# One transfer for two blocks of x and their key weights, in a hybrid decoder layer on eight cores

## The chip, the cores and the metric

The program runs on the 8 cores of one Trainium2 chip, four on each die. Every core works on its own 64 of the 512 tokens, and no core waits for another. The metric is the device time of the slowest core, in microseconds (us). Engines are named as in the profile: PE multiplies matrices (PEld loads its weights), DVE is the vector engine, ACT the scalar engine, and SP issues the transfers from the chip's memory (SPq is its sequencer).

## What is computed

The reference is one decoder layer in float32 (batch 1, 512 tokens, width 2048). The part that the change touches is the first: one projection of x gives, among others, the latent queries (512 wide), and the latent keys with the rotary part (256 + 64 = 320 wide).

```python
h = jnp.einsum('bsd,de->bse', x, w_in)
c_q, c_kv, k_r, gate_b, gate_c, x_c = jnp.split(h, IN_SPLITS, axis=-1)
q  = jnp.einsum('bsr,re->bse', rms_norm(c_q, q_norm_g), w_uq)
kv = jnp.einsum('bsr,re->bse', rms_norm(c_kv, kv_norm_g), w_ukv)
...
mixed = jnp.concatenate([attn_out, conv_out], axis=-1)
x = layer_norm(ALPHA * x + mixed @ w_out, ln1_g, ln1_b)
g, u = split(causal_dwconv(x @ w_gate_up, ffn_conv_w))
x = layer_norm(ALPHA * x + (silu(g) * u) @ w_down, ln2_g, ln2_b)
```

A core needs the latent keys of all 512 tokens, but everything else only for its own 64 (and two or four before them). So it multiplies the whole of x by the keys' weights, and from then on only its own rows by all other weights, of which it reads every byte: 197.6 MB a core.

## The kernel before

**Stages.** All weights, and x in the first stages, come through one stream of stages. A stage is one slice of memory of up to 128 x 2048 float32 (1 MB), and it goes through three hands. SP issues its transfer into a ring of 12 slots (`raw`, `RAW`; from the feed-forward part on 14, the two more in `raw_more`). ACT rounds it to a high part in `wh` (L372, `high_of_piece`). DVE subtracts that from the raw slice and leaves the low part in `wl` (L377, `low_of_piece`). PE then makes three products with it, high by high, high by low and low by high (L523, `products`, for most stages; L555 for the latent keys). `wh` and `wl` have four places (`SPLIT`). A slot of `raw` is free once DVE has made the low part (`split_lo`, `wait_free`), a place of `wh`/`wl` once PE has used the stage (`stage_used`). ACT and DVE write out in their code, stage by stage, when the split of the stage four places ahead comes (`after(s)`), between their other work; both run in that order.

**The first eight stages.** Stages 0, 2, 4 and 6 are x, transposed: four blocks of 128 rows by 512 tokens each. Stages 1, 3, 5 and 7 are the keys' weights for the same four blocks, 4 x 320 columns. The first four stages (`EARLY`) come in pieces (`FIRST_CUTS`): block 0, block 1, then blocks 2 and 3 together for stages 0 and 1; halves for stages 2 and 3. SP issues a piece of x and a piece of weights in turn, 14 transfers in all (L464 for pieces, L460 for whole stages), with the small constants behind stage 5. PE goes block by block: 4 groups of 128 tokens by 3 products, 12 matmuls of 320 columns (L555), and adds `stage_used` by two after four blocks. From each x stage ACT and DVE also copy the core's own columns, 4 x 68, into `xth` and `xtl` (L852 `own_high`, L1093 `own_low`), which PE takes for all that follows up to the output projection; a place of an x stage is free only after these copies (`xt_hi`, `xt_lo`, `X_STAGES`).

**What follows.** Stages 8 to 11 are the latent queries' weights, 12 matmuls each (L523). After the split of stage 13 ACT squares the latent keys (L873), moves them, loads a table (L879), splits stage 14, and copies the latent queries out (L885, `cq`). PE, which has gone through stage 12 by then, waits for that copy and transposes it (L572, `turn_cq`). It goes on with six stages' worth of products (x72 in the chain of waits), transposes keys and queries, and comes to L615 (`latent_queries`), which waits for ACT's copies of the queries (L944) that stand in ACT's order behind the split of another stage. After the attention PE makes L665 (`heads_out`); its end (`ov_done`) frees the room on which the two more slots lie, and SP waits for it with all that is behind in its queue. Then come the output projection, the first layer norm (L750 transposes its result), 11 chunks of the feed-forward part, and the second layer norm.

Of the kernel before, what the change touches and what calls it, by code (L numbers as in the profile page):

```python
# [23 lines left out]
P = 128  # L24
# [47 lines left out]
EARLY = 4  # L72
# [12 lines left out]
X_STAGES = (S_KV, S_KV + 2, S_KV + 4, S_KV + 6)  # L85
# [17 lines left out]
FIRST_CUTS = {0: (0, 1, 2, 4), 1: (0, 1, 2, 4), 2: (0, 2, 4), 3: (0, 2, 4)}  # L103
# [69 lines left out]
def hybrid_layer(nc, consts, masks, vectors, positions, x_rows, x_all, w_q, w_kv, w_uq, w_uk, w_uv,  # L173
                 w_mix, w_out, w_gate_up, w_down, kv_gain, ln2_g, ln2_b, out):
    with ExitStack() as ctx:
# [158 lines left out]
        def length(s):  # L334

            return 4 * KV_WIDE if S_KV <= s < S_Q and (s - S_KV) % 2 == 1 else STAGE
# [9 lines left out]
        def pieces_to(s, n=0):  # L346

            first = s // 2 * 2 if s < EARLY else s
            before = sum(len(pieces(q)) for q in range(first) if q not in UNSPLIT)
            return before + (2 * n + s % 2 if s < EARLY else n) + 1  # L350

# [13 lines left out]
        def own_columns(v, s):  # L365

            return v[:, s % SPLIT, :].rearrange("p (k n) -> p k n", n=SEQ)[:, :, 0:XROWS].bitcast(F32)
# [12 lines left out]
        def split_high(s):  # L380
# [5 lines left out]
            if s - SPLIT in X_STAGES:  # L386
                nc.scalar.wait_ge(xt_hi, X_STAGES.index(s - SPLIT) + 1)
# [3 lines left out]
        def split_low(s):  # L391

            if s >= S_END or s in UNSPLIT:
                return
            if s - SPLIT in X_STAGES:
                nc.vector.wait_ge(xt_lo, X_STAGES.index(s - SPLIT) + 1)
            for n in range(len(pieces(s))):
                low_of_piece(s, n)
# [35 lines left out]
        def _(sp):  # L434
# [78 lines left out]
        def _(pe):  # L513
# [31 lines left out]
            for g in range(4):  # L545
                s = S_KV + 2 * g
                xh, xl = (v[:, s % SPLIT, :].rearrange("p (k n) -> p k n", n=SEQ) for v in (wh, wl))
                w3h, w3l = hi_lo(s + 1, KV_WIDE)
                for k in range(4):
                    wait_split(k, s)  # L550
                    wait_split(k, s + 1)
                    for t in range(TT):
                        tok = slice(t * P, (t + 1) * P)
                        for q, (v, w) in enumerate(((xh, w3h), (xh, w3l), (xl, w3h))):
                            last = pe.matmul(bank(B_KV[t])[:, 0:KV_WIDE], v[:, k, tok], w[:, k, :],  # L555
                                             start=(g == 0 and k == 0 and q == 0), stop=(g == 3 and k == 3 and q == 2))
                last.then_inc(stage_used, 2)
# [5 lines left out]
            pe.wait_ge(xt_hi, 4)  # L563
            pe.wait_ge(xt_lo, 4)
# [278 lines left out]
        def _(act):  # L843
# [10 lines left out]
            for s in range(0, EARLY, 2):  # L854
                for n in range(len(pieces(s))):
                    high_of_piece(s, n)
                    high_of_piece(s + 1, n)
            for g in range(EARLY // 2):
                own_high(g)
            for s in range(S_KV, S_KV + 6):  # L860
                after(s)
                if s in (S_KV + 1, S_KV + 3):
                    own_high((s + 3) // 2)
            after(S_KV + 6)
# [681 lines left out]
```

## Time and profile before

| | |
|---|---|
| median of 3 runs | 617.09 us (615.47 to 628.5) |
| profiled execution | 616.95 us |
| its span, slowest core (7) | 615.1 us |
| its spans on the eight cores | 604.9 to 615.1 us |
| PE busy | 568.5 us (92%) |
| DVE busy | 513.8 us (84%) |
| ACT busy | 406.6 us (66%) |
| memory read over the span | 197.64 MB, 322 GB/s |

The span runs from the first to the last instruction of a core; the execution's time has 1.85 us more around it. Busy shares are means over the whole span, and matmuls overlap, so 92% doesn't say that PE is the limit everywhere. Times in the rows below count from the start of the core's own span. The clock is the share of TensorE's full clock of 2.4 GHz that was granted; 0.50 is its lower level, 1.2 GHz.

### The profile page before, as it was taken

Reading aid. Unit: us, or ns where it says so; the run is one execution under the profiler, and the core shown is the slowest. Engines: PE = TensorE matmul, PEld = TensorE weight load, DVE = VectorE, ACT = ScalarE, POOL = GpSimd, SP = SyncE. Lnnn points to the kernel's source line nnn. Section 1 sums busy time; section 2 is a strip of 40 time slices with the busy share of each in tenths; the row PEclk is TensorE's granted clock in tenths of the full one; section 3 lists DMA queues with packets and bytes.
Section 4 is the critical chain, followed back from the end, with each engine's and each line's share of the span. In section 5 each row is a group of like instructions: output and inputs, shape, how many; then the busy total and the mean of one; then the engine's idle time right before and its main releaser. Section 6 shows DMA issues by size and latency. Waiting matters only on the chain.

```text
span 615.1 us, 6568 instructions; the slowest of 8 cores (604.9 to 615.1 us)
## 1 busy us (share of the span) xinstructions
PE 568.5 (92%) x2583; PEld 363.4 (59%) x2583; DVE 513.8 (84%) x459; ACT 406.6 (66%) x332; POOL 0.2 (0%) x4
## 2 busy tenths in 40 slices
PE   7899989999999989999999999998887987988984
PEld 5895656556765555565666666655544555455552
DVE  3687977765768889999998999898887978888796
ACT  3559955645558677787767777667666676666672
POOL 0000000000000000000000000000000000000000
PEclk9899997999999989999999999999999899999998
DMA  8999999999959999999999999999999999999981
GB/s 215 319 339 344 335 336 344 334 345 341 322 177 326 338 339 346 344 339 327 347 340 343 346 336 331 347 340 352 339 338 334 343 344 341 341 334 335 344 295 34
DMA packets 29458, 198.58 MB, mean 323 GB/s; under 512 B 3435, under 2 KB 3948, under 8 KB 6066
## 3 DMA queue, kind: packets, MB, share of 16 engines
q1 hardware_dynamic: 29268, 197.91, 95.1%
q8 instruction: 20, 0.33, 0.2%
q10 hardware_dynamic: 160, 0.26, 0.1%
q14 instruction: 10, 0.08, 0.1%
HBM read 197.64 MB, written 0.52 MB: 322 GB/s over the span
## 4 chain that ended last, share of the span: by engine, by line
PE 44%; DMA 39%; DVE 9%; ACT 4%; issue 2%; SPq 1%; DVEq 0%; ACTq 0%
PE psum L523 33%; DMA raw<-in_w_down 27%; DVE wl L377 7%; DMA raw_more<-in_w_down 5%; DMA raw<-in_w_mix 5%; ACT wh L372 3%; PE psum L821 2%; DMA raw<-in_x_all 2%; PE psum L655 1%; PE psum L631 1%; PE psum L797 1%; PE psum L615 1%; SPq L464 1%; PE psum L632 1%; PE psum L832 1%
## 5 line engine op out<-in xcount | busy, mean ns | idle before, releaser
L377 DVE TENSOR_TENSOR wl<-raw,wh 128x2048 fp32r<-128x2048 f32 (+4 forms) x177 | 373.0, 2124 | 80.9 <-ACT wh L372 80.1
L372 ACT CAST wh<-raw 128x2048 fp32r<-128x2048 f32 (+4 forms) x177 | 311.9, 1778 | 145.2 <-PE psum L523 55.7
L523 PE MATMUL psum<-wh,x1h 128*66 128x512 f32 x352 | 140.5, 399 | 9.5 <-DVE wl L377 7.8
L523 PE MATMUL psum<-wh,x1l 128*66 128x512 f32 x352 | 139.1, 395 | 0.0
L523 PE MATMUL psum<-wl,x1h 128*66 128x512 f32 x352 | 139.1, 395 | 0.0
L523 PEld LDWEIGHTS psum<-wh,x1h 128*66 128x66 f32 x352 | 48.3, 137 | 52.0 <-DVE wl L377 12.0
L821 PE MATMUL psum<-wh,acts 128*128 128x512 f32 x168 | 69.6, 414 | 2.7 <-DVE wl L377 2.7
L523 PEld LDWEIGHTS psum<-wh,x1l 128*66 128x66 f32 x352 | 48.2, 137 | 33.6 <-issue 0.6
L821 PE MATMUL psum<-wl,acts 128*128 128x512 f32 x168 | 67.6, 402 | 0.0
L523 PEld LDWEIGHTS psum<-wl,x1h 128*66 128x66 f32 x352 | 48.3, 137 | 29.7 <-issue 0.6
L523 PE MATMUL psum<-wh,xth 128*66 128x512 f32 (+1 forms) x160 | 64.1, 401 | 0.0
L523 PE MATMUL psum<-wl,xth 128*66 128x512 f32 (+1 forms) x160 | 63.4, 396 | 0.0
L523 PE MATMUL psum<-wh,xtl 128*66 128x512 f32 (+1 forms) x160 | 63.2, 395 | 0.0
L377 DVE TENSOR_TENSOR wl<-raw_more,wh 128x2048 fp32r<-128x2048 f32 x20 | 45.6, 2290 | 7.0 <-ACT wh L372 7.0
L372 ACT CAST wh<-raw_more 128x2048 fp32r<-128x2048 f32 x20 | 38.0, 1906 | 12.1 <-DMA raw_more<-in_w_gate_up 6.7
L821 PEld LDWEIGHTS psum<-wh,acts 128*128 128x128 f32 x168 | 32.7, 195 | 13.0 <-DVE wl L377 5.3
L821 PEld LDWEIGHTS psum<-wl,acts 128*128 128x128 f32 x168 | 32.7, 195 | 6.8 <-issue 0.2
L523 PEld LDWEIGHTS psum<-wh,xtl 128*66 128x66 f32 (+1 forms) x160 | 22.1, 138 | 15.3 <-issue 0.4
L523 PEld LDWEIGHTS psum<-wh,xth 128*66 128x66 f32 (+1 forms) x160 | 22.2, 139 | 14.0 <-issue 0.7
L523 PEld LDWEIGHTS psum<-wl,xth 128*66 128x66 f32 (+1 forms) x160 | 22.2, 139 | 13.8 <-issue 0.2
L555 PE MATMUL psum<-wh 128*128 128x320 f32 x64 | 20.7, 324 | 5.3 <-DVE wl L377 5.3
L770 PE MATMUL psum<-const,gu_sb 66*128 66x66 f32 x88 | 9.6, 231 | 15.2 <-ACT gu_sb L1050 7.9
(179 smaller groups left out, 426.2 us busy)
## 6 DMA issues: line engine op xcount, KB each, us to landing
raw<-in_w_gate_up SPq DMA_DIRECT2D x75, 1024.0 KB, 29.9
raw<-in_w_down SPq DMA_DIRECT2D x38, 1024.0 KB, 32.4
raw<-in_w_mix SPq DMA_DIRECT2D x24, 1024.0 KB, 31.3
raw<-in_w_out SPq DMA_DIRECT2D x14, 1024.0 KB, 17.8
raw_more<-in_w_gate_up SPq DMA_DIRECT2D x13, 1024.0 KB, 32.8
raw_more<-in_w_down SPq DMA_DIRECT2D x5, 1024.0 KB, 29.3
raw<-in_w_q SPq DMA_DIRECT2D x4, 1024.0 KB, 24.3
raw<-in_w_uq SPq DMA_DIRECT2D x3, 1024.0 KB, 32.4
```

The costliest lines, as they stand in the source:

```text
L372: nc.scalar.copy(wh[:, s % SPLIT, a:b], raw_of(s)[:, a:b]).then_inc(split_hi, 1)
L377: nc.vector.tensor_tensor(wl[:, s % SPLIT, a:b], raw_of(s)[:, a:b], wh[:, s % SPLIT, a:b].bitcast(F32), ALU.subtract).then_inc(split_lo, 1)
L464: sp.dma_start(raw_of(s)[:, a:b], source[:, a:b]).then_inc(piece_landed[s][n], 16)
L523: ins = pe.matmul(dst, v(k), w[:, k, :], start=(first and k == 0 and q == 0), stop=(last_ and k == 3 and q == 2))
L555: last = pe.matmul(bank(B_KV[t])[:, 0:KV_WIDE], v[:, k, tok], w[:, k, :], start=(g == 0 and k == 0 and q == 0), stop=(g == 3 and k == 3 an ...
L615: last = pe.matmul(bank(B_QA[r][h // 4])[:, (h % 4) * ROWS:(h % 4 + 1) * ROWS], uk[:, h, r * P:(r + 1) * P], qnt[:, h * ROWS:(h + 1) * ROW ...
L631: pe.matmul(dst, qat[:, r, q], ct[:, r, :], start=(r == 0), stop=False)
L632: pe.matmul(dst, qrt[:, q], krt[:], start=False, stop=False)
L655: last = pe.matmul(bank(B_PV[b % 2])[:, r * Q_MAX:r * Q_MAX + n], ctok[:, t, r * P:(r + 1) * P], pt[:, t, 0:n], start=(t == 0), stop=(t == ...
L770: last = pe.transpose(bank(B_GUT[side])[:, k * ROWS:(k + 1) * ROWS], gu_sb[:, side, k * P:(k + 1) * P], ident[0:ROWS, 0:ROWS])
L797: last = pe.matmul(bank(B_DOWN[n]), a_wide[:, k, :], raw_of(s)[:, k * 512:(k + 1) * 512], start=False, stop=(k == 3))
L821: last = pe.matmul(bank(B_DOWN[n]), acts[:, c % 2, k, :], w[:, k, :], start=(c == 0 and k == 0 and q == 0), stop=(c == CHUNKS - 1 and k == ...
```

## The change

x and the keys' weights are laid out together in memory: for each of the 16 blocks of 128 rows, 512 columns of x and behind them its 320 columns of weights (`KV_UNIT`, 832 columns). A stage of the first eight is now two blocks, 1664 columns. The stages stay eight, the bytes are the same, and the slots, the places and the order of everything from stage 8 on stay as they are.

- The first two stages come in halves of 832 columns, one block each; the other six in one transfer. That makes 10 transfers where there were 14. The constants stand behind the sixth stage.
- ACT and DVE split 832 or 1664 columns at a time, and copy the own columns (2 x 68) of each of the eight stages.
- PE waits once for each block in the first two stages and once for two blocks in the others, and adds `stage_used` by one after two blocks.

```diff
-EARLY = 4
+EARLY = 2
-X_STAGES = (S_KV, S_KV + 2, S_KV + 4, S_KV + 6)
+KV_UNIT = SEQ + KV_WIDE
-FIRST_CUTS = {0: (0, 1, 2, 4), 1: (0, 1, 2, 4), 2: (0, 2, 4), 3: (0, 2, 4)}
+FIRST_CUTS = {s: (0, 2, 4) for s in range(EARLY)}
...
-            return 4 * KV_WIDE if S_KV <= s < S_Q and (s - S_KV) % 2 == 1 else STAGE
+            return 2 * KV_UNIT if S_KV <= s < S_Q else STAGE
...
-            if s - SPLIT in X_STAGES:
-                nc.scalar.wait_ge(xt_hi, X_STAGES.index(s - SPLIT) + 1)
+            if S_KV <= s - SPLIT < S_Q:
+                nc.scalar.wait_ge(xt_hi, s - SPLIT - S_KV + 1)
...
-            for g in range(EARLY // 2):
-                for n in range(len(pieces(S_KV + 2 * g))):
-                    load_piece(S_KV + 2 * g, n, x_all[g])
-                    load_piece(S_KV + 2 * g + 1, n, w_kv[g])
-            for g in range(EARLY // 2, 4):
-                load(S_KV + 2 * g, x_all[g])
-                load(S_KV + 2 * g + 1, w_kv[g])
-                if g == EARLY // 2:
+            for g in range(8):
+                load(S_KV + g, x_kv[g])
+                if g == 5:
                     sp.dma_start(const[:], consts).then_inc(const_landed, 16)
...
-            for g in range(4):
-                s = S_KV + 2 * g
...
-                for k in range(4):
-                    wait_split(k, s)
-                    wait_split(k, s + 1)
+            for s in range(S_KV, S_Q):
+                high, low = units(wh, s), units(wl, s)
+                for k in range(2):
+                    wait_split(2 * k, s)
...
-                last.then_inc(stage_used, 2)
+                last.then_inc(stage_used, 1)
...
-                s = S_KV + 2 * g
+                s = S_KV + g
                 act.wait_ge(split_hi, pieces_to(s, len(pieces(s)) - 1))
-                act.copy(xth[:, 4 * g:4 * g + 4, :], own_columns(wh, s)).then_inc(xt_hi, 1)
...
+                act.copy(xth[:, 2 * g:2 * g + 2, :], own_columns(wh, s)).then_inc(xt_hi, 1)
+            for s in range(SPLIT):
+                split_high(s)
+            for g in range(SPLIT):
                 own_high(g)
...
+            for g in range(8):
+                after(S_KV + g)
+                if g + SPLIT < 8:
+                    own_high(g + SPLIT)
```

DVE's code is changed as ACT's. Its angle steps, which need the constants, stand between the same stages as before.

SP's queue at the start of the program, before the change, from the second halves of stages 2 and 3 on:

```order
L464 DMA raw<-in_x_all 128x1024
L464 DMA raw<-in_w_kv 128x640
L460 DMA raw<-in_x_all 128x2048
L460 DMA raw<-in_w_kv 128x1280
L474 DMA const<-in_consts 128x323
L475 DMA pos<-in_positions 128x5
L460 DMA raw<-in_x_all 128x2048
L460 DMA raw<-in_w_kv 128x1280
L476 DMA vec<-in_vectors 128x324
```

And SP's queue after the change, from its first transfer on:

```order
L466 DMA raw<-in_x_kv 128x832 x4
L462 DMA raw<-in_x_kv 128x1664 x4
L471 DMA const<-in_consts 128x323
L472 DMA pos<-in_positions 128x5
L462 DMA raw<-in_x_kv 128x1664 x2
L473 DMA vec<-in_vectors 128x324
```

The constants keep their place in the stream of bytes, behind three quarters of x and its weights; the transfers around them have become fewer and, in the first two stages, longer.

ACT's order in the same part of the program, before the change, from the last pieces of stages 2 and 3 to the squares of the latent keys (`xth` takes the own columns):

```order
L372 CAST wh<-raw 128x1024
L372 CAST wh<-raw 128x640
L852 CAST xth<-wh 128x272 x2
L372 CAST wh<-raw 128x2048
L372 CAST wh<-raw 128x1280
L852 CAST xth<-wh 128x272
...
L372 CAST wh<-raw 128x2048 x6
L873 ACTIVATE ct,kv_sq<-psum 128x256 x4
```

And ACT's order after the change, from its first split to the same squares:

```order
L374 CAST wh<-raw 128x832 x4
L374 CAST wh<-raw 128x1664 x2
L847 CAST xth<-wh 128x136 x4
L374 CAST wh<-raw 128x1664
L847 CAST xth<-wh 128x136
...
L374 CAST wh<-raw 128x1664
L847 CAST xth<-wh 128x136
L374 CAST wh<-raw 128x2048 x6
L864 ACTIVATE ct,kv_sq<-psum 128x256 x4
```

The splits have the same columns in other portions, the own columns are copied eight times at half the size, and from the six splits of 2048 columns on nothing has moved.

## Rows read from the trace of the kernel before

**Rows 1.** Cores: span and mean granted clock of three.

```profile
core 0: 614.6 us, clock 0.970
...
core 4: 615.1 us, clock 0.971
...
core 7: 615.1 us, clock 0.980
```

**Rows 2.** Page, part 2: what the transfers moved, 40 slices of 15.4 us.

```profile
GB/s 215 319 339 344 335 336 344 334 345 341 322 177 326 338 339 346 344 339 327 347 340 343 346 336 331 347 340 352 339 338 334 343 344 341 341 334 335 344 295 34
```

**Rows 3.** Chain that ended last, core 7: start, us, what; to 176 us.

```profile
21.43 29.07 DMA raw<-in_w_mix
50.57 1.92 ACT wh L372
...
57.81 0.57 ACT res L885
...
58.89 16.67 PE psum L523 x72
...
89.06 1.95 issue
91.01 6.00 PE psum L615 x32
97.02 6.51 PE psum L523 x24
...
172.47 3.52 PE psum L665 x32
```

**Rows 4.** Waits of SP's queue: engine, line, releaser, total, times, longest.

```profile
SPq L460 <- PE psum L665: 9.2, 1, 9.2
```

**Rows 5.** Waits from 360 to 600 us, core 7.

```profile
ACT wh L372 <- DMA raw<-in_w_gate_up: 30.5, 29, 1.8
```

**Rows 6.** Stretches, core 7: PE, PEld, DVE, ACT, POOL busy; clock, DMA share, GB/s.

```profile
2.00:4.00 2.00, 2.00 (x6) 1.57 (x5) 0.00 (x0) 0.02 (x1) 0.00 (x0) 1.00 0.72 76
4.00:6.00 2.00, 2.00 (x6) 1.52 (x6) 0.00 (x0) 0.00 (x0) 0.00 (x0) 1.00 0.84 120
6.00:8.00 2.00, 1.88 (x7) 1.17 (x5) 0.47 (x1) 0.98 (x2) 0.00 (x0) 1.00 0.99 223
...
28.00:30.00 2.00, 2.00 (x8) 2.00 (x9) 1.83 (x6) 0.93 (x1) 0.00 (x0) 0.50 0.99 357
...
592.00:595.00 3.00, 2.76 (x9) 1.46 (x9) 2.93 (x5) 0.61 (x2) 0.00 (x0) 1.00 0.98 390
```

**Rows 7.** The same stretches of core 0.

```profile
2.00:4.00 2.00, 2.00 (x6) 1.57 (x5) 0.00 (x0) 0.02 (x1) 0.00 (x0) 1.00 0.81 109
4.00:6.00 2.00, 2.00 (x6) 1.52 (x6) 0.00 (x0) 0.37 (x1) 0.00 (x0) 1.00 0.92 276
6.00:8.00 2.00, 2.00 (x8) 1.59 (x7) 1.09 (x2) 0.69 (x2) 0.00 (x0) 1.00 0.99 336
```

**Rows 8.** Page, part 5: the first of a block's three products for the latent keys.

```profile
L555 PE MATMUL psum<-wh 128*128 128x320 f32 x64 | 20.7, 324 | 5.3 <-DVE wl L377 5.3
```

**Rows 9.** Timeline of PE, core 7: the first matmuls after the latent keys.

```profile
43.44 0.69 PE L562 MATMUL psum<-kvg,ones_row 1*128 1x256 f32 x2
```

**Rows 10.** Timeline of ACT, core 7: first splits, one copy of own columns.

```profile
6.88 0.98 ACT L372 CAST wh<-raw 128x512 fp32r<-128x512 f32 x2 [4.86 <-DMA raw<-in_x_all]
...
25.43 0.41 ACT L852 CAST xth<-wh 128x272 fp32r<-128x272 f32 x1
```

**Rows 11.** Waits from 0 to 65 us, core 7.

```profile
ACT wh L372 <- DMA raw<-in_x_all: 15.5, 7, 4.9
```

**Rows 12.** Chain of core 2, which doesn't wait before L615.

```profile
88.11 3.52 PE psum L615 x32
91.63 5.56 PE psum L523 x24
```

**Rows 13.** Ten microseconds of core 4, at and behind L615.

```profile
91.00:101.00 10.00, 9.86 (x40) 8.53 (x41) 8.32 (x8) 5.56 (x7) 0.00 (x0) 0.52 1.00 332
```

More of the change, by code:

```diff
@@ L346, in pieces_to @@
         def pieces_to(s, n=0):
-            first = s // 2 * 2 if s < EARLY else s
-            before = sum(len(pieces(q)) for q in range(first) if q not in UNSPLIT)
-            return before + (2 * n + s % 2 if s < EARLY else n) + 1
+            return sum(len(pieces(q)) for q in range(s) if q not in UNSPLIT) + n + 1
         def landed(s, n):
@@ L543, in _ @@
                 pe.matmul(bank(B_ACC[0]), zeros[:, 0:P], zeros, start=True, stop=True)
[L545 to L551 removed]
+            for s in range(S_KV, S_Q):
+                high, low = units(wh, s), units(wl, s)
+                for k in range(2):
+                    wait_split(2 * k, s)
                     for t in range(TT):
                         tok = slice(t * P, (t + 1) * P)
[L554 to L557 removed]
+                        for q, (v, w) in enumerate(((high, high), (high, low), (low, high))):
+                            last = pe.matmul(bank(B_KV[t])[:, 0:KV_WIDE], v[:, k, tok], w[:, k, SEQ:KV_UNIT],
+                                             start=(s == S_KV and k == 0 and q == 0),
+                                             stop=(s == S_Q - 1 and k == 1 and q == 2))
+                last.then_inc(stage_used, 1)
             pe.wait_ge(kvg_landed, 16)
@@ L848, in own_high @@
             def own_high(g):
-                s = S_KV + 2 * g
+                s = S_KV + g
                 act.wait_ge(split_hi, pieces_to(s, len(pieces(s)) - 1))
-                act.copy(xth[:, 4 * g:4 * g + 4, :], own_columns(wh, s)).then_inc(xt_hi, 1)
[L854 to L858, printed above, removed]
-                own_high(g)
[L860 to L864, printed above, removed]
-            after(S_KV + 7)
+                act.copy(xth[:, 2 * g:2 * g + 2, :], own_columns(wh, s)).then_inc(xt_hi, 1)
+            for s in range(SPLIT):
+                split_high(s)
+            for g in range(SPLIT):
+                own_high(g)
+            for g in range(8):
+                after(S_KV + g)
+                if g + SPLIT < 8:
+                    own_high(g + SPLIT)
             after(S_Q)
@@ L1014, in silu, with move_ln2 @@
                 act.activation(sg[:], y[:, 0], ACT.Silu).then_inc(silu_done, 1)
+            def move_ln2(i):
+                act.wait_ge(ln2_spread, i + 1)
+                act.copy(ln2_part(i), bank(B_GUT[0])).then_inc(ln2_moved, 1)
             def high_of_act(c):
@@ L1082, in _, with after_keys @@
             dve.memset(eps[:, 1:2], RMS_EPS).then_inc(set_up, 1)
-            for s in range(0, EARLY, 2):
-                for n in range(len(pieces(s))):
-                    low_of_piece(s, n)
-                    low_of_piece(s + 1, n)
             def own_low(g):
-                s = S_KV + 2 * g
+                s = S_KV + g
                 dve.wait_ge(split_lo, pieces_to(s, len(pieces(s)) - 1))
-                dve.tensor_copy(xtl[:, 4 * g:4 * g + 4, :], own_columns(wl, s)).then_inc(xt_lo, 1)
-            for g in range(EARLY // 2):
+                dve.tensor_copy(xtl[:, 2 * g:2 * g + 2, :], own_columns(wl, s)).then_inc(xt_lo, 1)
+            def after_keys(g):
+                after(S_KV + g)
+                if g + SPLIT < 8:
+                    own_low(g + SPLIT)
+            for s in range(SPLIT):
+                split_low(s)
+            for g in range(SPLIT):
                 own_low(g)
-            after(S_KV)
-            after(S_KV + 1)
-            own_low(2)
+            after_keys(0)
+            after_keys(1)
             steps = [0]
@@ L1116, in _ @@
             step(dve.tensor_tensor(turns_lo, turns, turns_hi, ALU.subtract))
-            after(S_KV + 2)
-            after(S_KV + 3)
-            own_low(3)
+            after_keys(2)
+            after_keys(3)
             parts = two_pi_parts()
@@ L1123, in _ @@
                 if size == parts[2]:
-                    after(S_KV + 4)
-                    after(S_KV + 5)
+                    after_keys(4)
+                    after_keys(5)
                 for n in counts:
@@ L1131, in _ @@
             assert steps[0] == N_ANGLE, steps
-            after(S_KV + 6)
-            after(S_KV + 7)
+            after_keys(6)
+            after_keys(7)
             for g in range(4):
@@ L1512, in laid_out @@
     }
+    w_kv = cut(KV_COL, B_COL).reshape(4, 4, P, KV_WIDE).transpose(0, 2, 1, 3)
     before = 2 * BACK
```

26 lines of the change are left out of this document (13 added, 13 removed).

## The prediction

> **What bounds the kernel now.** I read the cores first. The slowest three end within 0.5 us of each other, 614.6, 615.1 and 615.1 [rows 1], so a gain that reaches one of them alone is worth half a microsecond, and each has to be followed. The profiled execution took 616.95 us, 1.85 more than its span, and is within 0.14 of the median 617.09; I sum against 616.95.
>
> The page's transfer row is next [rows 2]. Two slices stand out against a level of about 340 GB/s: the first (215), and the twelfth, 169 to 184 us (177). Everything else is full. The twelfth has its reason in SP's queue, which waits 9.2 us for L665 [rows 4]; in the chain L665 starts at 172.47 and ends at 175.99 [rows 3]. From there on the transfers run without a break, and the second half waits for them: between 360 and 600 us ACT waits 29 times for gate and up weights alone, 30.5 us in all [rows 5]. So whatever moves the end of L665 moves the restart of the stream, and with it the end; a microsecond won at the start counts only if it reaches L665.
>
> What does L665 hang on? The chain of core 7 reads so [rows 3]. A transfer of w_mix, issued at 21.43, lands at 50.5. ACT splits it (50.57), and then goes in its own order through the squares of the keys, a table load and another split to the copy of the latent queries at 57.81. PE starts on that copy, runs 72 matmuls from 58.89 and more without a gap, waits 1.95 us at 89.06 and starts L615 at 91.01. The 1.95 is the wait for ACT's copies of the queries, behind a split that waited for its transfer. So both marks, 57.81 and 91.01, follow the stream of bytes. After 91.01 PE is the limit up to L665.
>
> The reader should notice what is not in that chain: the matmuls of the latent keys, L555, though they sat idle 5.3 us for their splits [rows 8] and end at 43.44 [rows 9]. Behind them PE has the 60 matmuls of stages 8 to 12. At 16.67 / 72 = 0.2315 us each [rows 3] these take 13.9 us, so PE is at the copy at about 57.9, against 57.81 plus 0.57 for the copy. The two paths meet there nearly level on core 7. Shortening only PE's gives nothing.
>
> **The change part by part.**
>
> *PE in the latent keys.* The new unit hands PE two blocks at a time where a whole stage pair had four, and frees the places of `wh` after two. Of the 5.3 us of idle time I expect about half to go: the first block comes 0.3 to 0.5 us later, because one split of 832 columns takes the place of two (0.98 us together [rows 10]) of which DVE could start after the first; the wait for the third quarter, after which the clock was at 0.50 from 28 to 30 us [rows 6], should vanish, since its first two blocks are split while PE still has two. With the matmuls that then run at 2.4 instead of 1.2 GHz that is 2.65 + 1.0, some 3.5 us. L555 would end near 40 and PE reach the copy of the queries near 54.4, somewhat later if it has to wait for the split of stage 10, which stands behind DVE's angle steps. Bounds: 0 to 5.3 + 1.0, the idle time and half of the 2 us at the lower clock. Value in the sum: 0, because the copy still comes at 57.81 by the stream. The wait in front of it grows from 0.5 us to 4, or to 2 if the stream comes earlier as below; that wait is new, and the third rival is about it. Behind it on PE stand all the products of w_mix; nobody but PE waits for it, since ACT and DVE go by the transfers.
>
> *ACT and DVE.* The columns split are the same. The own columns cost ACT eight copies for four; at 0.41 us for a whole one [rows 10] and between half and all of it for a half, that is 0 to 1.6 us more. In this part ACT waits 15.5 us for x to land [rows 11], which covers it; without that cover it would be on ACT's way to 57.81 and cost up to 1.6. The same on DVE. Value 0.
>
> *The transfers.* Four transfers fewer, and SP's issues end earlier, but SP is far ahead: the transfer that lands at 50.5 was issued 29 us before. The bytes in front of that landing are the same. What can change is the rate of the slow start. Core 7 moves 76, 120 and 223 GB/s in three stretches of 2 us from 2 us on [rows 6]. Against 340 that is a shortfall of (264 + 220 + 117) x 2 us = 1.20 MB, or 3.5 us of transfer time. Core 0, with the same transfers, lacks (231 + 64 + 4) x 2 = 0.60 MB, 1.8 us [rows 7]. The first pieces have 2 KB and 1.25 KB for each partition; the new ones 3.25 KB. If the length of the pieces makes the start slow, all of it goes; if it is the start itself, none. For the second speaks that two cores with the same pieces differ twofold, and that the last slices of w_down, again 2 KB pieces, come at 390 GB/s among whole ones [rows 6]. A loss has a bound too: the first split starts at most 0.5 us later, and nothing else could delay the stream. With ends of -0.5 and +3.5 I take half the shortfall, 1.75 us on core 7 (and on 4, which I count like it) and 0.9 on core 0.
>
> The Trainium skill has a rule here, in "DMA: Bandwidth & Descriptors", section Bandwidth: few large transfers come nearer the peak, with 138 GB/s measured for 64 KB and 341 for 1 MB. By it the whole start would speed up, which is the first rival. In this case the row at 592 us disagrees, for small pieces that follow others in a full queue.
>
> *Carried to the end.* A stream that is 1.75 us earlier at 50.5 moves 57.81, 91.01 and L665 by as much. Core 7: 615.1 - 1.75 = 613.35; core 0: 614.6 - 0.9 = 613.7. The slowest is then core 0, 1.4 below 615.1.
>
> *The clock behind L615.* L615 took 6.00 us on core 7, and the 24 matmuls after it 6.51 [rows 3]; on core 2, which came there without a wait, 3.52 and 5.56 [rows 12]. The wait of 1.95 us thus cost another 3.4 us at the lower clock. Whether it falls differs by core. My value is 0 change, with ends -3.4 (no fall any more) and +2.9 (the third rival).
>
> Sum: 616.95 - 1.4 + 0 + 0 + 0 = 615.5.
>
> **The rivals.**
>
> *First: the short pieces are the slow start.* Then the shortfall goes whole: core 7 to 615.1 - 3.5 = 611.6, core 0 to 614.6 - 1.8 = 612.8, which is the slowest: 616.95 - 2.3 = 614.7. For it: the rate climbs as the pieces grow. Against: core 0, and the row at 592 us.
>
> *Second: the idle time moves forward and the clock at L615 is saved.* If PE waits 2 to 4 us in front of the copy and its clock falls there, as it did at 28 us, for some 3 to 4 us, PE comes 1.5 to 2 us later to L615. This uses up the 1.95 us of wait, and the fall behind L615 doesn't happen. Each of the slowest cores then wins about 3.4 us more: core 0 to 610.3, so 616.95 - 4.8 = 612.2. For it: core 2, whose PE comes to L615 without a gap, is by far the fastest there. Against: all three must have it at once.
>
> *Third: the new wait costs more than its slack.* The lower clock lasted nearly 10 us on core 4 (0.52 from 91 to 101 us [rows 13]), a loss of 4.8. The same in front of the copy at 57.81 makes PE 4.8 - 1.95 = 2.85 us late at L615, and if the clock falls there nevertheless, nothing comes back: 616.95 + 2.85 = 619.8 with no gain in the stream. It decides from the point at which the lower clock lasts more than 2 x 1.95 = 3.9 us. The Trainium skill, "TensorE: Matmul & The Clock Gate", section on HAM oscillation, says the same of waits for transfers between bursts of matmuls: each burst after one starts cold. By that rule this rival and not the second would be the likelier one; the rows show the fall on cores 4 and 7, and none before L615 on core 2.
>
> *Fourth: nothing reaches the end.* The start is as slow as before, the copy stays at 57.81: 617.0.
>
> **How the numbers follow.** Chances: forecast (615.5, on its own 614.0 to 616.9) 0.40; first rival 0.12; second 0.15; third 0.15; fourth 0.18. The range for 8 in 10 takes in the first and second rival on one side and most of the third on the other: 612.0 to 619.5. Two per cent, about what a measurement of this kernel can tell from no change, is 12.3 us. The whole slow start and a saved fall of the clock make 6.9 together, and the worst case 2.9, so both outer classes are left only what I haven't seen: faster 0.02, within 0.95, slower 0.03.
>
> **What would show it.** Right: in the profile after, L555's idle time is about half of 5.3 and L562 starts at 39 to 41 instead of 43.44; L885 starts 1 to 2 us before 57.81, with a wait of PE in front of the transposes of 2 to 4 us; the first three stretches of core 7 add up to some 600 instead of 419 GB/s; L665 moves as L885. Wrong: L885 moves by the same 3.5 us as L562 (then PE and not the stream was the limit there), or L562 doesn't move; the clock is at 0.50 around 58 us on most cores and L665 is later than before (third rival); or the end moves and L665 doesn't, which would break the step that carries the gain.

## The result and the profile after

| | kernel before | kernel after |
|---|---|---|
| median of the measurement, us | 616.28 | 630.89 (625.73 to 636.71, 4 runs) |
| ratio to before | | 1.0207, 95% interval 1.0159 to 1.0255 |
| profiled execution, us | 616.95 | 636.71, span of the slowest core 634.9 |
| the same pair on the third chip, us (run f1) | 615.25 | 613.32, ratio 0.9970 (0.9949 to 0.9991) |

The forecast was 615.5 and the range 612.0 to 619.5. A ratio leaves out executions in which one die was more than 1% behind the other at a lower clock: 1.0207 rests on two executions after in which cores of both dies had mean clocks under 0.95, 0.9970 on nine without such a core, and the counts below take in every execution.

The cores come first, as in [rows 1]. Before, their mean clocks were 0.97 to 0.99.

```profile
core 0: 623.5 us, clock 0.935
...
core 4: 634.9 us, clock 0.836
core 5: 634.8 us, clock 0.836
core 6: 624.1 us, clock 0.869
core 7: 618.5 us, clock 0.880
```

The page's clock row for the slowest core reads 8 nearly throughout, with the transfers full all the same up to the weights' end, but for a longer gap near 180 us (283, 199, 142, where [rows 2] has one slice of 177). The first slice is 256 instead of 215.

```profile
PEclk8888888888888887888888888888888888999998
...
GB/s 256 330 337 338 348 345 328 330 346 283 199 142 308 347 340 338 328 330 343 346 346 338 330 347 348 338 347 327 346 342 346 348 339 328 348 339 344 337 77 33
```

When does the clock fall? Stretches of core 0 (columns as in [rows 6]):

```profile
8.00:12.00 4.00, 4.00 (x29) 4.00 (x28) 2.58 (x3) 1.78 (x2) 0.00 (x0) 0.98 1.01 305
12.00:16.00 4.00, 2.86 (x18) 2.58 (x16) 1.85 (x2) 2.12 (x2) 0.00 (x0) 0.81 0.99 333
16.00:40.00 24.00, 23.87 (x145) 23.67 (x145) 21.43 (x31) 15.19 (x16) 0.00 (x0) 0.81 0.98 324
...
174.00:178.00 4.00, 4.00 (x23) 2.85 (x23) 3.90 (x7) 1.12 (x1) 0.00 (x0) 0.95 0.72 238
178.00:200.00 22.00, 22.00 (x117) 14.58 (x116) 15.65 (x12) 15.25 (x13) 0.00 (x0) 1.00 0.68 202
```

The granted clock is 0.81, neither 0.50 nor 1.00. It begins near 12 us, some 4 us into the latent keys' products (L549, which was L555), and lasts 163 us, though PE is busy with hardly a break all that time and stays so when the clock returns. Cores 1 to 3 fall within 1 us of core 0, each by its own time. Cores 4 and 5 fall already near 6.6 us, a little ahead of their first such product (6.9 us on core 4), while PE still multiplies zeros, and are back at 540 us; cores 6 and 7 don't have this level until 239 us, and then have it to their end:

```profile
6.00:8.00 2.00, 2.00 (x12) 1.76 (x11) 1.20 (x2) 0.89 (x1) 0.00 (x0) 0.88 0.96 255
8.00:40.00 32.00, 30.92 (x188) 30.44 (x186) 26.19 (x35) 19.07 (x19) 0.00 (x0) 0.81 1.00 330
...
540.00:550.00 10.00, 10.00 (x47) 7.59 (x46) 8.43 (x6) 8.92 (x7) 0.00 (x0) 0.98 1.00 351
```

(core 4), and core 7:

```profile
235.00:240.00 5.00, 5.00 (x22) 2.90 (x21) 4.97 (x6) 3.03 (x3) 0.00 (x0) 0.98 0.98 346
240.00:300.00 60.00, 60.00 (x242) 37.80 (x241) 55.55 (x46) 41.22 (x29) 0.00 (x0) 0.81 1.00 339
```

So one profile shows the change twice: core 7 without the 0.81 up to 239 us, core 0 with it. The chain of waits of core 7, which answers to [rows 3]:

```profile
16.92 0.96 DVE wl L379
17.88 29.22 DMA raw<-in_w_mix
47.17 1.91 ACT wh L374
...
54.39 0.58 ACT res L876
...
86.19 1.71 issue
87.90 3.76 PE psum L610 x32
91.66 5.56 PE psum L520 x24
...
166.16 3.52 PE psum L660 x32
```

The landing of w_mix is 3.4 us earlier than before, so is the copy L876 (54.39 against 57.81), L610 3.1, and L660, on which the restart of the stream hangs, 6.3 us (166.16 against 172.47). The chain of core 0, in which PE follows on PE from 16 us on:

```profile
56.97 18.91 PE psum L520 x72
...
91.15 4.21 PE psum L610 x32
...
180.84 3.52 PE psum L660 x32
```

The 72 matmuls take 18.91 us instead of 16.67, 13% more, and L660 starts 14.7 us later than on core 7. At 13% more, 163 us of such work would have taken 144 at full clock, which is 19 us; some of it goes into waits that core 7 has and core 0 hasn't, such as the 1.71 us before L610.

The slowest core is not 0 but 4, and it loses more behind L660 than ahead of it. Its L660 starts 7.3 us later than before, its span is 19.8 us longer (634.9 against 615.1). The start of L660 on core 4, after and before:

```profile
181.52 4.21 PE psum L660 x32
```

```profile
174.20 3.52 PE psum L665 x32
```

Behind it 0.81 goes on to 540 us, and PE has no idle time from 240 to 500 us; core 4 after and before:

```profile
240.00:500.00 260.00, 260.00 (x1031) 165.85 (x1030) 229.13 (x180) 176.60 (x123) 0.00 (x0) 0.81 1.00 340
```

```profile
240.00:500.00 260.00, 249.26 (x1097) 154.72 (x1096) 239.50 (x188) 186.06 (x128) 0.00 (x0) 0.99 1.00 341
```

The transfers move as much, and PE falls behind them. Core 7 shows the same: its L660 comes 6.3 us earlier than before, but it ends 3.4 us later (618.5 against 615.1), at 0.81 from 239 us to its end. At 592 us, where the last weights still came at 390 GB/s [rows 6], its transfers are over and PE is still at work:

```profile
592.00:595.00 3.00, 3.00 (x12) 2.23 (x12) 2.90 (x7) 0.76 (x2) 0.00 (x0) 0.81 0.00 0
```

From the start of L660 to the end cores 0 to 3 take 441 to 444 us, as the eight cores before (438 to 446); cores 4 to 7 take 452 to 455, some 10 us more.

### The profile page after: what moved, and what is told of

It is laid out like the page before. It is cut to its first block, busy times and chain, and to the rows that moved or that the text cites. A ratio compares the mean times of both kernels' runs of the same rounds, so it can differ in the third digit from the quotient of the medians.

```text
span 634.9 us, 6561 instructions; the slowest of 8 cores (618.5 to 634.9 us)
## 1 busy us (share of the span) xinstructions
PE 618.0 (97%) x2583; PEld 402.5 (63%) x2583; DVE 515.4 (81%) x459; ACT 405.3 (64%) x332; POOL 0.2 (0%) x4
## 4 chain that ended last, share of the span: by engine, by line
PE 87%; DVE 8%; ACT 2%; DMA 2%; issue 1%; SPq 0%; DVEq 0%; ACTq 0%
PE psum L520 62%; PE psum L816 10%; DVE wl L379 6%; PE psum L549 4%; PE psum L650 2%; PE psum L626 2%; DMA raw<-in_x_kv 2%; ACT wh L374 1%; PE psum L792 1%; PE psum L627 1%; PE psum L755 1%; PE psum L765 1%; PE psum L827 1%; PE psum L660 1%; PE psum L610 1%
## 5 line engine op out<-in xcount | busy, mean ns | idle before, releaser
L379 DVE TENSOR_TENSOR wl<-raw,wh 128x2048 fp32r<-128x2048 f32 (+3 forms) x173 | 373.0, 2172 | 95.0 <-ACT wh L374 94.2
L374 ACT CAST wh<-raw 128x2048 fp32r<-128x2048 f32 (+3 forms) x173 | 310.7, 1811 | 131.9 <-PE psum L520 105.9
L520 PE MATMUL psum<-wh,x1h 128*66 128x512 f32 x352 | 151.2, 430 | 3.2 <-issue 1.7
L520 PE MATMUL psum<-wl,x1h 128*66 128x512 f32 x352 | 150.4, 427 | 0.0
L520 PE MATMUL psum<-wh,x1l 128*66 128x512 f32 x352 | 150.3, 427 | 0.0
L520 PEld LDWEIGHTS psum<-wh,x1h 128*66 128x66 f32 x352 | 53.6, 152 | 44.2 <-issue 6.8
L520 PEld LDWEIGHTS psum<-wh,x1l 128*66 128x66 f32 x352 | 53.6, 152 | 37.1 <-issue 0.4
L520 PE MATMUL psum<-wh,xth 128*66 128x512 f32 (+1 forms) x160 | 70.1, 438 | 0.0
L520 PE MATMUL psum<-wh,xtl 128*66 128x512 f32 (+1 forms) x160 | 69.3, 433 | 0.0
L520 PE MATMUL psum<-wl,xth 128*66 128x512 f32 (+1 forms) x160 | 69.3, 433 | 0.0
L549 PE MATMUL psum<-wh 128*128 128x320 f32 x64 | 21.6, 337 | 1.1 <-DVE wl L379 1.1
## 6 DMA issues: line engine op xcount, KB each, us to landing
raw<-in_w_down SPq DMA_DIRECT2D x38, 1024.0 KB, 14.7
```

Source lines behind the costliest of these rows:

```text
L374: nc.scalar.copy(wh[:, s % SPLIT, a:b], raw_of(s)[:, a:b]).then_inc(split_hi, 1)
L379: nc.vector.tensor_tensor(wl[:, s % SPLIT, a:b], raw_of(s)[:, a:b], wh[:, s % SPLIT, a:b].bitcast(F32), ALU.subtract).then_inc(split_lo, 1)
L520: ins = pe.matmul(dst, v(k), w[:, k, :], start=(first and k == 0 and q == 0), stop=(last_ and k == 3 and q == 2))
```

## The experiments

Theories, as they were named along the way. **A**: the latent keys' products, denser now and at once on all cores, set off the 0.81. **B**: chance; the kernel has nothing to do with it. **C**: it matters when these products begin. **D**: it is the pause of PE behind the first of them, and the restart. **E**: a longer run of products of zeros ahead keeps it off. Both kernels begin with 16 products of zeros on PE (`WARM_FIRST`, L540), while the first pieces are on their way; some of the experiments change their number. The measure is how many executions take over 622 us; in each of those whose cores are known, of every kernel here, two or more had a mean clock of 0.95 or less. Each of the five sets of runs was on another chip, and on each the kernel before ran between the others; the kernel after ran on the first, the third and the fourth.

| chip | kernel | over 622 us | median, us | ratio to before |
|---|---|---|---|---|
| measurement | before; after | 1 of 4; 4 of 4 | 616.28; 630.89 | 1.0207 (1.0159 to 1.0255) |
| first | before | 3 of 29 | 616.80 | |
| | e2 before again | 0 of 12 | 616.07 | 0.9986 (0.9963 to 1.0009) |
| | e1 after | 6 of 7 | 626.64 | none |
| | e3 one product | 0 of 12 | 614.43 | 0.9965 (0.9946 to 0.9984) |
| | e4 short pieces | 4 of 13 | 615.56 | 0.9971 (0.9946 to 0.9996) |
| second | before | 1 of 35 | 615.83 | |
| | e5 late after | 1 of 12 | 617.64 | 1.0031 (1.0007 to 1.0055) |
| | e6 late before | 0 of 12 | 617.56 | 1.0019 (0.9994 to 1.0044) |
| | e7 paced | 1 of 12 | 616.09 | 0.9990 (0.9969 to 1.0011) |
| | e8 zeros between | 0 of 13 | 616.37 | 1.0012 (0.9988 to 1.0036) |
| third | before | 4 of 35 | 615.25 | |
| | f1 after | 3 of 12 | 613.32 | 0.9970 (0.9949 to 0.9991) |
| | f2 late after | 0 of 12 | 613.42 | 0.9971 (0.9947 to 0.9995) |
| | f3 late before | 0 of 12 | 613.96 | 0.9976 (0.9955 to 0.9998) |
| | f4 paced | 4 of 12 | 614.29 | 0.9976 (0.9951 to 1.0001) |
| fourth | before | 2 of 28 | 616.99 | |
| | g1 after | 7 of 10 | 627.40 | 0.9936 (0.9909 to 0.9964) |
| | g2 late after | 0 of 12 | 614.80 | 0.9962 (0.9941 to 0.9982) |
| | g3 idle start | 1 of 9 | 619.96 | 1.0032 (1.0004 to 1.0060) |
| | g4 half delay | 1 of 12 | 613.92 | 0.9953 (0.9930 to 0.9976) |
| fifth | before | 1 of 19 | 614.75 | |
| | h1 early, filled | 4 of 12 | 614.31 | 0.9982 (0.9965 to 0.9999) |
| | h2 late, pause | 2 of 8 | 619.40 | 1.0063 (1.0042 to 1.0084) |

**Both kernels again (e1, e2).** No edit.

> The changed kernel once more, unaltered. Theory A (the change makes TensorE's granted clock fall to 0.81 on whole groups of cores, because all cores now do the products for the latent keys at once and without gaps): in every run at least two cores have a mean clock under 0.96, and the time is 624 to 637 us. Theory B (that clock came by chance in the first runs): most runs have all cores at 0.97 or more, and then the time is 610 to 614 us, below the kernel before.

> The kernel before, unaltered, as the yardstick for how often its cores get the low clock. Theory A: few runs, one in four or fewer, have cores with a mean clock under 0.96; the time is 615 to 617 us. Theory B: as often as the changed kernel.

Six of seven against 3 of 41 on one chip, the runs one among the other: B falls. In the profiled execution of e1 only cores 2 and 3 fall, again with the first products, and they end last (621.1 and 622.1 us, the others 604.0 to 613.2). In two of the seven a whole die has a mean clock of 0.81 and ends at 642 to 644 us, the other die at 604 to 613. Stretches of core 2:

```profile
8.00:12.00 4.00, 3.62 (x25) 3.36 (x24) 3.07 (x3) 1.78 (x2) 0.00 (x0) 1.00 1.05 325
12.00:16.00 4.00, 3.12 (x20) 2.84 (x20) 1.89 (x1) 2.76 (x2) 0.00 (x0) 0.85 0.99 320
...
184.00:188.00 4.00, 4.00 (x22) 2.48 (x21) 1.26 (x3) 1.91 (x3) 0.00 (x0) 1.00 0.74 250
```

**One product of three (e3).**

```diff
-                        for q, (v, w) in enumerate(((high, high), (high, low), (low, high))):
+                        for q, (v, w) in enumerate(((high, high),)):
...
```

> The changed kernel with one of the three products for the latent keys (high by high); the two with a low part are left out, so PE does a third of the matmuls there and waits in between. Theory A: the clock of 0.81 is gone (no cores under 0.96 but for the single falls to 0.50), and the time is 610 to 614 us, since the path to the latent queries' copy goes by the transfers. Theory B, or a cause outside these products (transfers, the queries' products): the low clock comes as often as in the changed kernel, 624 us and more.

None of 12. With a third of the matmuls PE waits in this stage (11.1 us ahead of L549), and the transfers are those of the kernel after. So the new transfers by themselves don't bring it on; the products have a part in it. The time, 0.9965, is hardly less than f1's 0.9970, where all three products are there.

**Short pieces (e4).** The first two stages' halves come as two transfers each, 512 and 320 columns, from the new layout.

```diff
...
-                sp.dma_start(raw_of(s)[:, a:b], source[:, a:b]).then_inc(piece_landed[s][n], 16)
+                cut = [a, a + SEQ, b] if s in FIRST_CUTS else [a, b]
+                for c, d in zip(cut, cut[1:]):
+                    sp.dma_start(raw_of(s)[:, c:d], source[:, c:d]).then_inc(piece_landed[s][n], 16)
```

> The changed kernel with each half of the first two stages sent in two transfers again, 512 and 320 columns, from the new layout in memory. If the length of the pieces made the start slow (2 KB and 1.25 KB against 3.25 KB), the first three stretches of 2 us from 2 us on move about 210 GB/s on average on the slow cores again, as before. If the old layout did (pieces of 2 KB at a distance of 8 KB in memory), they move about 250 as in the changed kernel. Theory A on the clock: a slow, uneven start gives fewer runs with the clock of 0.81; theory B: no difference.

Four of 13 lies between the kernel before and the kernel after on this chip. The start of core 7 in e4,

```profile
2.00:4.00 2.00, 2.00 (x6) 1.57 (x5) 0.00 (x0) 0.02 (x1) 0.00 (x0) 1.00 0.90 271
4.00:6.00 2.00, 2.00 (x6) 1.52 (x6) 0.69 (x1) 0.89 (x1) 0.00 (x0) 1.00 0.70 114
6.00:8.00 2.00, 2.00 (x13) 1.74 (x11) 0.34 (x1) 0.42 (x1) 0.00 (x0) 1.00 0.91 271
```

and in e2, the kernel before on the same chip:

```profile
2.00:4.00 2.00, 2.00 (x6) 1.57 (x5) 0.00 (x0) 0.02 (x1) 0.00 (x0) 1.00 0.64 83
4.00:6.00 2.00, 2.00 (x8) 1.58 (x8) 0.00 (x0) 0.00 (x0) 0.00 (x0) 1.00 0.78 145
6.00:8.00 2.00, 0.86 (x4) 0.38 (x2) 0.64 (x2) 1.07 (x2) 0.00 (x0) 1.00 0.97 233
```

The GB/s columns add up to 656 with short pieces in the new layout, 461 before, and 756 in e1. On this core a third of the slow start is the pieces' length. But not all cores start slowly before: over the same three stretches four cores of e2 add up to 725 to 764, with the same short pieces, and four to 391 to 469; the eight of e4 add up to 647 to 724, those of e1 to 747 to 771. So the larger part is a slow start of half the cores in the old layout or order, and no run here tells what it comes from.

**Late start (e5, e6, f2, f3, g2).** In the kernel after and in the kernel before:

```diff
-WARM_FIRST = 16
+WARM_FIRST = 48
```

> The kernel after with 48 instead of 16 products of zeros at the start: the latent keys' products begin some 7 us later, find more blocks split, and run with next to no idle. Theory A (dense products of the latent keys on all cores at once set off the clock of 0.81): at least 8 of 10 executions have cores at 0.81, median 622 to 645 us; executions without it some 3 to 5 us above 614, since PE is late by what it no longer overlaps. Theory C (it is the meeting of the products with the first transfers' sudden start, before 12 us): the products begin after it, so at most 3 of 10 executions have such cores. Theory B (chance of this chip's hours): as the kernel before, 6 of 29, in both late kernels.

> The kernel before, with its old layout and order of transfers, and the same 48 products of zeros: its latent keys' products begin some 7 us later and lose most of their 5.3 us of idle, but end at about the same time. Theory A: executions with cores at 0.81 become common, 4 or more of 10, against 6 of 29 of the kernel before; executions without it within 1 us of 616.5. A rival by which the new layout or its transfers set off the clock: as the kernel before, about 2 of 10, median 616 to 618 us.

On this second chip the clock behaves otherwise, and nothing is told apart: 0.81 comes in short stretches (15.1 us on core 0 of e5, within which is the middle row), and one die has mean clocks of about 0.95 or less in every execution, those of the kernel before too.

```profile
20.00:24.00 4.00, 4.00 (x29) 4.00 (x28) 2.39 (x3) 2.31 (x4) 0.00 (x0) 1.00 1.02 339
28.00:36.00 8.00, 8.00 (x51) 8.00 (x50) 6.99 (x10) 3.81 (x3) 0.00 (x0) 0.81 1.01 344
44.00:48.00 4.00, 4.00 (x20) 2.44 (x19) 3.93 (x4) 1.91 (x1) 0.00 (x0) 1.00 0.98 336
```

> 48 products of zeros ahead of the latent keys, new layout. On a chip like the first: theory A (dense products on all cores) 8 of 10 executions with long stretches at 0.81; theory C (products that meet the transfers' start before 12 us) at most 3 of 10. On a chip like the second: 617 to 618 us as there, and nothing is told apart.

> 48 products of zeros, old layout. On a chip like the first: theory A 4 or more of 10 executions with long stretches at 0.81; theory C, and a rival by which the layout sets it off, 2 of 10 at most. On a chip like the second: 617 to 618 us.

> 48 products of zeros, so the latent keys begin at about 14 us and run without a pause. Theory A (dense products): at least as many long stretches as the control. Theories C, D and E: at most 1 in 10, and 612 to 615 us, as on the third chip.

None of 36 on the third and fourth chips. The chain of core 0 in f2 shows what these kernels do:

```profile
1.45 12.80 PE psum L540 x48
14.25 28.16 PE psum L549 x192
...
43.03 14.01 PE psum L520 x60
57.29 16.66 PE psum L520 x72
```

The 192 products run without a single wait, in 28.16 us: denser than in the kernel after, where they pause. A expects as many or more executions with the loss as in the kernel after, and there is none. The shift of 7 us costs next to nothing (613.42 against 613.32 in f1), because the wait before the copy and the one before L610 (1.4 us in core 0's chain of f1, none in f2's) take part of it up.

g2 also shows why a low mean clock alone says little. All of its 12 executions had a pair of cores at 0.94, and none was over 617.82 us. In the profiled one it is cores 2 and 3:

```profile
core 1: 608.1 us, clock 0.984
core 2: 610.3 us, clock 0.942
core 3: 612.5 us, clock 0.937
```

Their stretch of 159 us begins at 229 us, where transfers are the limit; core 2, and below it core 1 at full clock:

```profile
226.00:380.00 154.00, 154.00 (x629) 99.08 (x628) 135.29 (x108) 103.20 (x71) 0.00 (x0) 0.82 1.00 340
```

```profile
226.00:380.00 154.00, 152.49 (x695) 96.44 (x694) 148.09 (x120) 114.34 (x78) 0.00 (x0) 1.00 1.00 339
```

Both move the same bytes, 340 and 339 GB/s, and the spans of cores 2 and 3 are among those of the others. So a stretch of this length costs time on the first 175 us, where PE is the limit, and none that shows here; the longer ones of cores 4 to 7 above do cost. Where the stretch lies in the other eleven executions isn't known; their times only say that it isn't at the start. By A's own words, at least as many long stretches as the control, g2 doesn't speak against A: by the mean clocks all of its executions have one, and nine of ten in g1. What A leaves out is where they lie.

**Paced (e7, f4).** PE waits for both stages of a pair from the third stage on.

```diff
                 high, low = units(wh, s), units(wl, s)
                 for k in range(2):
                     wait_split(2 * k, s)
+                    if s >= EARLY and s % 2 == 0:
+                        wait_split(0, s + 1)
...
-                last.then_inc(stage_used, 1)
+                if s % 2 == 1:
+                    last.then_inc(stage_used, 2)
```

> The kernel after, in which PE from the third stage on waits for both stages of a pair and frees them together, as the kernel before did: same layout and transfers, idle put back between the products of pairs (some 2 to 4 us in all). Theory A: executions with cores at 0.81 fall to at most 4 of 10, and executions without it come to 614 to 616.5 us. Rivals by which layout or transfers set it off: 8 of 10 as the kernel after, median about 626 us.

> Both stages of a pair waited for, new layout. On a chip like the first: theory A at most 4 of 10 executions with long stretches, and 614 to 616.5 us without; theory C as the kernel after, 8 of 10, since the first stages are the same. On a chip like the second: 615 to 617 us.

With 4.3 us of idle ahead of the products on core 0, against 1.8 in f1, it has 4 of 12 and f1 3: thinning them out brings nothing that these counts could show, which is the second case against A.

**Zeros between (e8).**

```diff
                     wait_split(2 * k, s)
+                    for _ in range(2):
+                        pe.matmul(bank(B_ACC[0]), zeros[:, 0:P], zeros, start=True, stop=True)
```

> The kernel after, with two products of zeros of 512 columns ahead of each of the 16 blocks' twelve products: PE stays as busy, but a fifth of the time of this stretch goes to zeros (32 x 0.213 us = 6.8 us, less 1.1 us of idle that they fill). If real products per time decide (theory A in its narrow form): at most 4 of 10 executions with cores at 0.81, and executions without it 618 to 621 us. If a busy PE alone decides, whatever its operands: 8 of 10 or more, and a median above 630 us.

On the second chip, so it says nothing of the long stretches. Its median is 616.37, 0.5 us above that of the kernel before and below the 618 to 621 expected: most of the 32 products of zeros don't reach the end.

**Controls (f1, g1).**

> The kernel after once more, beside three variants on one chip, since the chip of the four runs before this one showed the level of 0.81 in short pieces of 4 to 27 us whatever the kernel, and that of the first four in stretches of 160 us and longer. If this chip is like the first: 8 of 10 executions with cores that stay at 0.81 for more than 100 us, median 624 to 632 us. If it is like the second, the mean clocks of one die are 0.91 to 0.94 for every kernel, no execution has a long stretch, and the kernel after takes 613 to 616 us, 1 to 3 us less than the kernel before.

> The control on this chip. Executions with a long stretch at 0.81: 9 of 10 if it is like the first chip, 1 of 4 if like the third, none if like the second; without such stretches 612 to 615 us, 0.3% below the kernel before.

f1 is like neither of the chips before it (8 of 10 or none expected, 3 of 12 found), and by itself 3 of 12 is not apart from the 4 of 35 of the kernel before. Its other nine executions show the change undisturbed. g1's 7 of 10 against 2 of 28 is clear; its ratio rests on three executions.

**Idle start and half delay (g3, g4).** 16 products of zeros and then a wait for the third stage's split; and 32 products of zeros.

```diff
+            wait_split(0, S_KV + 2)
             for s in range(S_KV, S_Q):
```

```diff
-WARM_FIRST = 16
+WARM_FIRST = 32
```

> 16 products of zeros as in the kernel after, then PE waits for the third stage's split, so that the latent keys begin at about 16 us after some 9 us of idle and then have no pause. Theories C and D: at most 1 in 10 with a long stretch; theory E (the run of zeros itself helps): as the control. In all of them some executions are slower by 2 to 6 us, since the idle engine may be granted 0.50 for a few us.

> 32 products of zeros, so the latent keys begin at about 10.5 us and have a pause of at most 1 us. Theory D (the pauses): as few long stretches as the late kernel. Theory C (the moment): between it and the control. Time without such stretches 611 to 614 us, the least of the four if the start at 7 us only adds waits and the start at 14 us costs PE's time.

One of 9 and one of 12, against 7 of 10. The idle start has no more zeros than the kernel after, so E falls. It pays for its 9.0 us of idle with the clock (0.50 from 10 to 13 us on, for 6.8 to 10.2 us) and is slower than before. The half delay starts the products at 10.4 to 11.3 us on the five cores read, without a wait, and has the lowest median on this chip: 613.92 us against 616.99 and 627.40.

**Filled pause and late pause (h1, h2).**

```diff
                 high, low = units(wh, s), units(wl, s)
+                if s == EARLY:
+                    for _ in range(16):
+                        pe.matmul(bank(B_ACC[0]), zeros[:, 0:P], zeros, start=True, stop=True)
```

```diff
-WARM_FIRST = 16
+WARM_FIRST = 48
...
+                if s == EARLY:
+                    wait_split(0, s + 3)
```

> The kernel after, with 16 products of zeros (3.7 us) ahead of the third stage's products, where PE paused for 2 to 4 us: it begins at 7 us and multiplies on. Theory C: long stretches at 0.81 from the first 20 us on as often as in the kernel after, 3 to 9 of 10 executions over 622 us. Theory D: at most 1 of 10. Without such a stretch 612 to 615 us, as the kernel after.

> 48 products of zeros, so the latent keys begin at about 14 us, and then PE waits ahead of the third stage for the sixth stage's split: a pause of about 3 us in the same place. Theory C: at most 1 of 10 executions over 622 us, the others 615 to 618 us, about 3 us above the late kernel. Theory D: 3 to 9 of 10 executions with long stretches from the first 30 us on. If neither kernel has any, this chip doesn't show them and it stays open.

The early start with its pause filled still has 4 of 12: D falls as the only cause, C expected just that. But the late start with a pause has 2 of 8, where C expected at most 1 of 10. So the early beginning seems enough, and a pause may be a second way to it; 4 of 12 and 2 of 8 against 1 of 19, without the kernel after on this chip, don't settle that.

## Why the prediction was wrong

*What bounds the kernel now.* Right, as far as a profile at full clock goes: the copy, L615 (now L610) and L665 (now L660) move with the stream. It left out one thing: up to 175 us PE has hardly any slack, so a PE that is slower by 13% becomes the bound at once. Core 0 is that case. Behind 175 us it has some, and 0.81 uses that up too when it lasts, as on cores 4 to 7.

*PE in the latent keys.* On undisturbed cores its mechanism was right, its size too small. On core 7 the idle time of L549 is 1.9 us, less than half of 5.3. L557 starts on this core at

```profile
37.77 0.69 PE L557 MATMUL psum<-kvg,ones_row 1*128 1x256 f32 x2
```

against 43.44 [rows 9] and the forecast 39 to 41. The wait ahead of the copy is there, as forecast at 2 to 4 us (waits of core 7, 40 to 60 us: total, times, longest):

```profile
PE psum L567 <- ACT res L876: 2.6, 1, 2.6
```

*The transfers.* Right in kind; the size fits the bytes and not the landing. The first stretches of core 7, for [rows 6]:

```profile
2.00:4.00 2.00, 2.00 (x6) 1.57 (x5) 0.00 (x0) 0.02 (x1) 0.00 (x0) 1.00 0.83 246
4.00:6.00 2.00, 2.00 (x7) 1.53 (x7) 0.42 (x1) 0.89 (x1) 0.00 (x0) 1.00 1.03 230
6.00:8.00 2.00, 2.00 (x12) 1.78 (x11) 0.64 (x2) 0.89 (x1) 0.00 (x0) 1.00 0.97 276
```

They add up to 752, not 600. Over the first 48 us core 7 moved 305 GB/s on average, before 293: 0.6 MB more, or 1.7 us at 340 GB/s, so the sum's 1.75 fits. The landing moved by 3.4 all the same, the first rival's size. This transfer was issued 3.55 us earlier, at 17.88 instead of 21.43 [rows 3], and landed 29.2 and 29.1 us later; in the chain its issue stands behind a split by DVE, before as after (before, core 7):

```profile
18.83 1.97 DVE wl L377 x2
```

So "SP is far ahead" left out that the issue of this transfer hangs on DVE. The rule of the Trainium skill, "DMA: Bandwidth & Descriptors", section Bandwidth, that large transfers come nearer the peak, pointed the right way. By e4 it is a third of the faster start on core 7, and four cores of e2 start as fast with short pieces.

*Carried to the end, and the clock behind L615.* Also the second rival's saving came, on core 7: 3.76 us for L610 and 5.56 behind it, instead of 6.00 and 6.51. Where nothing falls to 0.81 the end moves by -1.9 us on the third chip (613.32 - 615.25), against the -1.4 of the sum. That these are so close is luck: the landing moved by 1.65 us more than the sum had, the clock saved behind L610 gave another 3.2 on core 7 where the sum has 0, and not all of it arrives. L660 moves by 6.3 on core 7; its own end says nothing, because of 0.81 from 239 us on. In f2 the eight cores start L660 between 164.9 and 166.1 us and have spans of 603.0 to 611.7. So L660 alone doesn't set a core's end, and the step that carries each microsecond from L665 to the end is too simple; what adds the rest was not followed.

*The step that failed* is the one on the clock together with the closing bound, "both outer classes are left only what I haven't seen". The sum knew the granted clock as 1.00 or 0.50 and priced it only behind L615. A third level, 0.81, decided the measurement: 4 of 4 executions over 622 us there, 20 of 33 in all runs of this kernel, against 10 of 108 of the kernel before in the same four sets of runs. On core 0 it made PE's matmuls 13% slower for 163 us and L660 14.7 us later than on core 7. On the slowest core, of the 19.8 us by which its span is longer, 7.3 come ahead of L660 and 12.5 behind it. Density alone doesn't decide it, against A: f2's products are denser and none of its executions has the level for long, and g2's stretches, by its times, lie where they cost nothing. What costs is where the stretch begins and how long it lasts, and with products that start at 7 us it falls more often on the part of the program that PE limits. The Trainium skill has this level: "TensorE: Matmul & The Clock Gate", Part 1, section Seeing it yourself, tells of a current limit that takes the whole die to 13/16 of the clock once three of its cores run dense matmuls, and holds it while the load lasts. Weighed as a rule that speaks against the change it would have made a rival on the slower side. The trace agrees on the level (0.81) and on its beginning within 6 us of the first products, here on cores 0 to 5 and in e1 (on cores 4 and 5 a little ahead of them). It differs in that two cores of a die alone can have it (e1), that it ended after 159 to 163 us with PE still busy, and that the densest kernels on the third chip, f2 and f3, had none.

What stays open: why with the beginning at 7 us it falls on the start of the program and with one at 10.5 or 14 us rarely does; the part that a pause plays; and why chips differ, from 3 of 12 to 6 of 7 for the same kernel.

## What to carry to other kernels

A change that lets all cores begin their heaviest matmuls earlier can cost more through the clock than it wins in waits: look at each core's mean granted clock, over many executions and on more than one chip, before crediting or blaming the instructions. If PE can't use an earlier start anyway, because a later wait takes it up, start it later on purpose; here, on one chip, 16 more products of zeros kept the gain (0.9953 of before) and took 1 of 12 executions over 622 us instead of 7 of 10. A lowered clock costs at once where PE is the limit, and elsewhere once it has lasted long enough to use up what PE has to spare: 159 us from 229 us on cost nothing that shows, 0.81 from 239 us to the end some 10 us. So say where the stretch lies, and how long it is, before pricing it.

## What the runs showed that I had not expected

- A granted clock of 0.81 for 159 to 163 us on a pair of cores or a die, for most of 534 us on one pair and from 239 us to the end on another; on another chip in short stretches, 15.1 us on core 0 of e5.
- At 0.81 matmuls of 512 columns took 18.91 / 72 = 0.263 us instead of 0.232: 13% more, not the 23% of the clock's ratio.
- The start of the transfers nearly doubled on core 7 (752 against 419 over the same three stretches), most of it not through the length of the pieces: four cores of e2 start as fast with short ones.
